# The second block's scan in another order: early context scaling, smaller projections between heads, one Silu per gate

## The edit

- The scaling of the context tokens by the decays (XW) and the multiplications of level 1 move ahead of VectorE's copies of the GLA states; ScalarE empties the turned x before the exponential of the queries and keys.
- The first value tile is projected in two halves of 256 columns, one behind the turned x, one behind level 0. Levels 1 to 6 carry the halves of v's second tile and r's two; level 7 carries the first 256 columns of z. The other three quarters of z come after heads 0, 2 and 4.
- The row products of heads 0 to 2 come during levels 6 and 8, the others right behind a head's product; the decays get a place of their own (in hT), so that they can be made while the levels run.
- r and z are copied out raw, and one Silu over each whole gate follows. The GLA norm's root and scaling move behind the heads' weights; the weights of heads 0 and 1 are made between the two output tiles.

```diff
-        seg = area(14336, 2, 768)
+        seg = (hT[:, 2:5, SEQ:512], hT[:, 5:8, SEQ:512])
...
+            def own_columns(name, t, c):
+
+                w, b = own_weights(name), bank("A")
+                for k in range(KD):
+                    mm = pe.matmul(b[:, 0:SEQ], hT[:, k, t * P:t * P + P], w[:, k, c * SEQ:c * SEQ + SEQ], start=(k == 0), stop=(k == KD - 1))
+                mm.then_inc(S("fullA"), 1)
+
+            def own_half(name, t, b, half):
+
+                w = own_weights(name)
+                for k in range(KH * half, KH * half + KH):
+                    mm = pe.matmul(b[:, :], hT[:, k, t * P:t * P + P], w[:, k, :], start=(k == 0), stop=(k == KD - 1))
+                if half:
+                    mm.then_inc(S("fullA"), 1)
...
+            own_columns("v", 0, 0)
             pe.wait_ge(S("ssd_rows_ready"), due("ssd_rows_ready"))
...
             level(kc, qc, False)
+            own_columns("v", 0, 1)
...
                 level(v[:, 1], v[:, 0], l == 8)
-                next(own)
+                if l < 7:
+                    name, t = (("v", 1), ("r", 0), ("r", 1))[(l - 1) // 2]
+                    if l % 2:
+                        own_bank = bank("A")
+                    own_half(name, t, own_bank, 1 - l % 2)
...
+                if l == 6:
+                    row_out(0)
+                if l == 7:
+                    own_columns("z", 0, 0)
+                if l == 8:
+                    row_out(1)
+                    row_out(2)
...
-            row_out(0)
-            row_out(1)
             pe.wait_ge(S("states_ready"), due("states_ready"))
...
             for h in range(8):
-                if h < 6:
-                    row_out(h + 2)
                 pe.wait_ge(S("w_ready"), due("w_ready"))
...
                 mm.then_inc(S("fullA"), 1)
-                if h in (1, 2):
-                    next(own)
+                if h < 5:
+                    row_out(h + 3)
+                if h in (0, 2, 4):
+                    own_columns("z", (h + 2) // 4, 1 - h // 2 % 2)
...
             dve.wait_ge(S("xs_ready"), due("xs_ready"))
+            for c in range(2):
+                for d in range(2):
...
+                        dve.tensor_tensor(XW[:, 2 * (2 * c + d) + g, :].rearrange("p (h v) -> p h v", h=4),
...
+            dve.memset(flag, 0.0).then_inc(S("xw_ready"), 1)
+            dve.wait_ge(S("xw_ready"), due("xw_ready"))
+            level_ops(1)
             dve.memset(SG, 0.0).then_inc(S("dve_step"), 1)
...
             for t in range(2):
+                head_weights(t)
                 dve.wait_ge(S("fullD"), due("fullD"))
...
             start_norm(8, 128)
-            for h in range(8):
+            dve.wait_ge(S("silu_r_ready"), due("silu_r_ready"))
+            for h in range(2, 8):
                 head_weights(h)
-                if h:
+                if h > 3:
                     continue
...
             act.wait_ge(S("head_cols_ready"), due("head_cols_ready"))
+            act.wait_ge(S("ss_ready"), 1)
             head_exp(0)
+            take_own(silu_z[:, 0, 0:SEQ])
             head_exp(1)
-            root(8)
+            act.activation(silu_r, silu_r, ACT.Silu).then_inc(S("silu_r_ready"), 1)
+            act.wait_ge(S("silu_r_ready"), due("silu_r_ready"))
+            head_exp(2)
             for h in range(8):
-                if h < 6:
-                    head_exp(h + 2)
                 act.wait_ge(S("fullA"), due("fullA"))
...
-                if h in (1, 2):
-                    take_own(silu_z[:, h - 1, :], ACT.Silu)
+                if h < 5:
+                    head_exp(h + 3)
+                if h in (0, 2, 4):
+                    t, c = (h + 2) // 4, 1 - h // 2 % 2
+                    take_own(silu_z[:, t, c * SEQ:c * SEQ + SEQ])
...
+                if h == 5:
+                    act.activation(silu_z, silu_z, ACT.Silu).then_inc(S("silu_z_ready"), 1)
+                    act.wait_ge(S("silu_z_ready"), due("silu_z_ready"))
+                    root(8)
```

More of the change, by code:

```diff
@@ L454, in pe_block2, with own_weights @@
                 dense("DA"[t % 2], t, r, hT)
[L456 to L476, removed]
+            own_slot = {"v": r}
+            def own_weights(name):
+                if name not in own_slot:
+                    own_slot[name] = next_slot()
+                    pe.wait_ge(S(f"slot_landed{own_slot[name]}"), due(f"slot_landed{own_slot[name]}", 16))
+                return slot_view(own_slot[name])
+            def own_columns(name, t, c):
[9 more added lines that the diff above has]
+                    mm.then_inc(S("fullA"), 1)
             pe.wait_ge(S("xbc_ready"), due("xbc_ready"))
@@ L542, in pe_block2, with row_out @@
             mm.then_inc(S("fullD"), 1)
+            def row_out(h):
+                for row in (h, 8 + h):
+                    pe.wait_ge(S("freeA"), due("freeA"))
+                    b = bank_of("A", T.n["freeA"])
+                    pe.matmul(b[:, 0:258], ident[0:16, row:row + 1].to_broadcast([16, P]), cum_s[0:16, 0:258],
+                              start=True, stop=True).then_inc(S("fullA"), 1)
             for l in range(1, 9):
@@ L546, in pe_block2 @@
                 level(v[:, 1], v[:, 0], l == 8)
-                next(own)
+                if l < 7:
[3 more added lines that the diff above has]
+                    own_half(name, t, own_bank, 1 - l % 2)
+                    if t and l % 2 == 0:
+                        release("A")
+                if l == 6:
[5 more added lines that the diff above has]
+                    row_out(2)
                 if l > 1:
@@ L849, in take_level @@
             def take_level(l):
+                both = []
                 for par in range(2):
                     dve.wait_ge(S("fullD"), due("fullD"))
-                    b = bank_of("D", T.n["fullD"])
-                    if par and 0 < l < 7:
-                        level_args(l + 2)
+                    both.append(bank_of("D", T.n["fullD"]))
+                if 0 < l < 7:
+                    level_args(l + 2)
+                for par, b in enumerate(both):
                     if l == 8:
@@ L878, in dve_block2 @@
             dve.wait_ge(S("xs_ready"), due("xs_ready"))
+            for c in range(2):
+                for d in range(2):
+                    at = 160 + 32 * c + 24 * d
+                    for g in range(2):
+                        dve.tensor_tensor(XW[:, 2 * (2 * c + d) + g, :].rearrange("p (h v) -> p h v", h=4),
+                                          XS[:, 2 + c, g * 256:g * 256 + 256].rearrange("p (h v) -> p h v", h=4),
+                                          bc(cols[:, at + 4 * g:at + 4 * g + 4], HD), ALU.mult).then_inc(S("dve_step"), 1)
+                        dve.wait_ge(S("dve_step"), due("dve_step"))
+            dve.memset(flag, 0.0).then_inc(S("xw_ready"), 1)
+            dve.wait_ge(S("xw_ready"), due("xw_ready"))
+            level_ops(1)
             dve.memset(SG, 0.0).then_inc(S("dve_step"), 1)
@@ L905, in dve_block2 @@
                 dve.wait_ge(S("freeD"), due("freeD"))
[L907 to L917, removed]
             take_level(0)
@@ L969, in head_weights @@
                 w = W[:, h % 3, :]
-                s = seg[:, h % 2, :]
+                s = seg[h % 2]
                 products = BC[:, h // 4, :]
[L972 to L978, removed]
+                for out_, src, scalar, by in ((w[:, 0:128], s[:, 0, 0:128], col(0, h), products[:, 0:128]),
+                                              (s[:, 1, 128:256], s[:, 1, 128:256], col(0, 8 + h), BC_back[:, h // 4, 0:128]),
+                                              (w[:, 128:256], s[:, 0, 128:256], col(0, h), products[:, 128:256]),
+                                              (w[:, 256:384], s[:, 2, 0:128], col(1, 8 + h), products[:, 256:384]),
+                                              (w[:, 384:512], s[:, 1, 0:128], col(1, h), products[:, 384:512]),
+                                              (s[:, 2, 128:256], s[:, 2, 128:256], col(1, 8 + h), BC_back[:, h // 4, 128:256])):
+                    dve.scalar_tensor_tensor(out=out_, in0=src, scalar=scalar, in1=by, op0=ALU.mult, op1=ALU.mult).then_inc(S("dve_step"), 1)
                     dve.wait_ge(S("dve_step"), due("dve_step"))
                 w2 = w.rearrange("p (n i) -> p n i", n=4)[:, 0:4:3, :]
-                s2 = s[:, 384:896 - 128].rearrange("p (n i) -> p n i", n=3)[:, 0:3:2, :]
+                s2 = s[:, 1:3, 128:256]
                 dve.tensor_tensor(w2, w2, s2, ALU.add).then_inc(S("w_ready"), 1)
@@ L995, in dve_block2 @@
             start_norm(8, 128)
-            for h in range(8):
+            dve.wait_ge(S("silu_r_ready"), due("silu_r_ready"))
+            for h in range(2, 8):
                 head_weights(h)
-                if h:
+                if h > 3:
                     continue
[L1001 to L1010, removed]
+                o = O[:, h - 2, 0:512]
+                o3 = o.rearrange("p (h v) -> p h v", h=4)
```

(43 more changed lines are left out.)

6 lines of the change are left out of this document (3 added, 3 removed).

## What the kernel has to compute

```python
q, k, v, r, lr, z, xbc, dt_raw = jnp.split(h @ w_in, PROJ_SPLITS, axis=-1)
# GLA, per chunk and direction
decay = jnp.exp(jnp.where(mask, cum[:, :, None] - cum[:, None, :], -jnp.inf))
att   = jnp.einsum("bihk,bjhk,bijhk->bhij", qc, kc, decay)
# SSD, per chunk and direction
lmat   = jnp.exp(jnp.where(mask, seg, -jnp.inf))
scores = jnp.einsum("bihn,bjhn,bijh->bhij", cc, bc, lmat)
intra  = jnp.einsum("bhij,bjhp->bihp", scores, xc * dtc[..., None])
...
o_gla = rms_norm_2(y_gla, gla_norm) * jax.nn.silu(r)
y     = (y_ssd + d_skip[:, None] * xs) * jax.nn.silu(z)
o_ssd = rms_norm_2(y, ssd_norm)
return jnp.concatenate([o_gla, o_ssd], axis=-1) @ w_out
```

## The kernel as it stood

| What | Value |
|---|---|
| Time, median of 3 runs | 2452.9 us (2452.12 to 2455.08) |
| The profiled execution's own time | 2449.76 us |
| Its span in the profile | 2447.8 us |
| PE (TensorE matmul) busy | 2146.5 us, 88% |
| DVE (VectorE) busy | 688.9 us, 28% |
| ACT (ScalarE) busy | 394.3 us, 16% |
| Mean granted TensorE clock | 0.936 |
| HBM traffic | 241 GB/s over the span |
| Chain that ended last | PE 72%, DMA 17%, DVE 6%, ACT 3%, issue 2% |

### Its profile

One profiled execution on the slowest core, in us unless ns is written; L12 is line 12 of the kernel. 1 busy time (PEld: TensorE's weight loads), 2 busy tenths in 40 slices (PEclk: granted clock), 3 DMA queues, 4 the chain that ended last, 5 costly groups with the idle time before them and its releaser, 6 DMA issues.

```text
span 2447.8 us, 21071 instructions
## 1 busy us (share of the span) xinstructions
PE 2146.5 (88%) x8398; PEld 1013.0 (41%) x8398; DVE 688.9 (28%) x1642; ACT 394.3 (16%) x812; POOL 0.2 (0%) x4
## 2 busy tenths in 40 slices
PE   5989899998889897889899887888788897879998
PEld 2445444444323332335444332222223345548873
DVE  2365101145112121233611320111111557531001
ACT  3055100013000000011520110010000232441000
POOL 0000000000000000000000000000000000000000
PEclk9999999999989998989999888999989997879999
DMA  9139613201999999982575359999999320113342
GB/s 350 69 135 363 216 52 95 100 38 69 392 428 430 428 429 428 428 332 79 223 259 167 148 207 422 429 428 428 429 427 423 129 69 4 66 49 123 140 161 77
DMA packets 106411, 591.62 MB, mean 242 GB/s; under 512 B 8151, under 2 KB 12071, under 8 KB 81611
## 3 DMA queue, kind: packets, MB, share of 16 engines
q1 hardware_dynamic: 102720, 585.34, 59.6%
q10 hardware_dynamic: 3595, 4.95, 0.6%
HBM read 589.22 MB, written 1.05 MB: 241 GB/s over the span
## 4 chain that ended last, share of the span: by engine, by line
PE 72%; DMA 17%; DVE 6%; ACT 3%; issue 2%; DVEq 0%; SPq 0%; ACTq 0%
PE bank L1374 23%; PE bank L1703 17%; DMA weight_ring<-in_w_up_e 12%; PE bank L637 6%; PE bank L1323 4%; PE bank L408 3%; PE bank L656 3%; PE bank L1730 3%; DMA arena<-in_w_up_e 3%; PE bank L1340 2%; DMA weight_ring<-in_w_ada 2%; PE bank L1574 2%; PE bank L467 2%; PE bank L1691 2%; PE bank L1621 1%
## 5 line engine op out<-in xcount | busy, mean ns | idle before, releaser
L1703 PE MATMUL bank<-weight_ring,arena 128*64 128x512 f32 (+1 forms) x1664 | 502.6, 651 | 114.7 <-DMA weight_ring<-in_w_up_e 91.2
L1374 PE MATMUL bank<-weight_ring,arena 128*128 128x512 f32 (+1 forms) x1360 | 579.6, 588 | 7.0 <-DVE small L2192 4.3
L1374 PEld LDWEIGHTS bank<-weight_ring,arena 128*128 128x128 f32 x1360 | 260.4, 192 | 320.9 <-issue 309.0
L1703 PEld LDWEIGHTS bank<-weight_ring,arena 128*64 128x64 f32 (+1 forms) x1664 | 146.2, 134 | 379.7 <-issue 374.3
L1703 PE MATMUL bank<-arena 128*64 128x512 f32 (+1 forms) x384 | 184.6, 637 | 19.2 <-DMA weight_ring<-in_w_up_e 14.8
L1323 PE MATMUL bank<-const,arena 128*128 128x128 f32 (+4 forms) x808 | 121.6, 304 | 67.8 <-DVE arena L2045 10.2
L1730 PE MATMUL bank<-weight_ring,arena 128*64 128x512 f32 (+1 forms) x800 | 177.8, 593 | 0.3 <-DMA weight_ring<-in_w_down_e 0.3
L2715 ACT ACTIVATE arena<-bank 64x512 f32<-64x512 f32 (+1 forms) x64 | 37.7, 588 | 768.2 <-PE bank L1703 768.0
L637 PE MATMUL bank<-arena,weight_ring 128*128 128x256 f32 x704 | 154.0, 382 | 1.8 <-DVE small L2192 1.8
L1323 PEld LDWEIGHTS bank<-const,arena 128*128 128x128 f32 (+4 forms) x808 | 105.6, 178 | 119.5 <-issue 65.3
L637 PEld LDWEIGHTS bank<-arena,weight_ring 128*128 128x128 f32 x704 | 134.9, 192 | 20.9 <-DVE small L2192 2.2
(11 more groups left out here) (365 smaller groups left out, 1566.6 us busy)
## 6 DMA issues: line engine op xcount, KB each, us to landing
weight_ring<-in_w_gate_e SPq DMA_DIRECT2D x52, 2048.0 KB, 15.6
weight_ring<-in_w_up_e SPq DMA_DIRECT2D x52, 2048.0 KB, 12.3
weight_ring<-in_w_down_e SPq DMA_DIRECT2D x50, 2048.0 KB, 12.6
weight_ring<-in_w_ada SPq DMA_DIRECT2D x24, 2048.0 KB, 12.5
weight_ring<-in_w_in SPq DMA_DIRECT2D x23, 2048.0 KB, 10.3
arena<-in_w_down_e SPq DMA_DIRECT2D x14, 2048.0 KB, 14.6
arena<-in_w_gate_e SPq DMA_DIRECT2D x12, 2048.0 KB, 15.7
arena<-in_w_up_e SPq DMA_DIRECT2D x12, 2048.0 KB, 14.8
```

The costliest lines, as they stand in the source:

```text
L1374: mm = pe.matmul(b[:, 0:c1 - c0], lhs[:, k, t * P:t * P + P], slot_view(r)[:, k, c0:c1], start=(k == 0), stop=(k == ks - 1))
L1703: mm = pe.matmul(banks_[n][c:c + R, :], xgT[:, KH * half + k, e, 0:R], wide(r)[:, k, n * 512:n * 512 + 512], start=(half == 0 and k == 0), ...
```

## Measured

New time over old: 0.9883, so faster.

The changed kernel takes 2421.48 us (median of 4 runs, 2420.43 to 2430.49) against 2452.76 us before: a ratio of 0.9883, 95% interval 0.9864 to 0.9902, so 31.3 us less by the medians. Three of its four runs lie within 2 us of 2421; the fourth, 2430.49 us, is the profiled one. The same kernel was profiled once more in an execution of 2419.80 us ("the second execution"), so both are shown. One execution of the kernel before in a later round, 3198.22 us at a mean granted clock of 0.644 against 0.93 in its others, is left out of what it would be compared with.

A forecast was written before the change was run, and what follows sets the result against it. The prediction took the second block's scan to be bound by TensorE, VectorE and ScalarE waiting on each other in turn, not by weight transfers. Its terms, 3.5 + 2.5 + 18 + 1 = 25 us, gave 2428 us, range 2420 to 2439.

The forecast's parts named there:

- Early context scaling: Scan, state product: VectorE's context scaling moved into its idle wait starts the state product about 4 us earlier; 3.5 us saved.
- Fewer half projections in the levels: Scan levels, paced by TensorE: six carry a half projection, level seven a quarter, level eight none; 2.5 us saved.
- The heads: Head stretch, 49.0 us: z cut into quarters and two heads' weights made early let engines overlap, leaving 30 to 32; 18 saved.
- Fewer table loads and an early root: ScalarE's table loads reduced and the norm's root taken before the last heads: perhaps 1 us saved.
- TensorE's work and the clock: Head stretch: TensorE's remaining work, without a quarter and some row products, put near 31 us.
- The rival: Between heads, quarters and ScalarE's copies delay exponentials at low clock, and early value columns the context: 2460 us; slower 0.03.

## Afterwards

### Why the prediction was right, and where its steps missed

The forecast was 2428 us, 25 us less, range 2420 to 2439; measured were 2421.5 us and 31.3 us less. The main cause of the outcome is TensorE's idle time in the scan: from the gates' products to the feed-forward part it stood still for 44.5 us before and for 23.4 us after, in both profiled executions, with the same products to do. The rest is clock: those products took 171.4 us at a granted clock of 0.83 before, and 168.1 us at 0.87 or 161.0 us at 0.90 after.

- **Early context scaling, forecast 3.5 us.** The mechanism held: VectorE's 3.64 us moved beside TensorE's state products. With the first value tile back in the levels, so that nothing new stood ahead of it, the state product began 4.7 us earlier than before, where the forecast had said about 4 us; in the changed kernel, where half of that tile stands ahead of it, it began 1.7 and 3.4 us earlier. With the scaling put back late, the kernel gained 25.8 us and not 31.2 us, with 2.7 us more idle time.
- **Fewer half projections in the levels, forecast 2.5 us.** The direction was right, the size too small. From the state product to the first output product the two executions took 3.9 and 5.5 us less than before (57.4 us; 53.5 and 51.8 us). With the first value tile put back into the levels the gain fell by 4.3 us, with 3.3 us more idle time. When z and the order of the heads were put back as well, that tile alone was worth 9.2 us: 20.9 against 11.7 us.
- **The heads, forecast 18 us, and the reason given.** The stretch meant, from the end of the output products to the last head's product, fell from 49.0 to 26.3 and 28.0 us, by 22.7 and 21.0 us, where 30 to 32 us were forecast for its length. The reason given for its idle time was that z's two whole projections stand in front of a head's product. That is the step that missed. The trace of the kernel before speaks against it already: between the first output product and the last head's product TensorE stood idle for 11.9 us, and 7.6 us of it came before the first of the two projections, while VectorE finished the output tiles and made head 0's weights (4.46 us of waiting) and scaled by the GLA norm ahead of head 1's weights (3.16 us). The runs agree. With z in whole tiles and all else changed, the kernel still gained 24.9 us, with 1.0 us more idle time; with the old order of rows, exponentials and weights it gained only 20.1 us, with 6.4 us more idle time; with both put back, 20.9 us. The order is the largest single part, 11.1 us by the medians: with it put back, TensorE waited 4.46 us for the first head's weights, exactly as in the kernel before. The making of two heads' weights beside the output products, which removes this wait, was named in the forecast, but as a help beside the cut. The 3.16 us of the norm were not in it; with z and the order put back and the norm's scaling still late, head 1's product did not wait at all. The cut showed a gain only on top of the new order, and its 6.4 us by the medians lie within the overlap of the intervals. That the size came near is no support for the reason: 18 us was the stretch's length less TensorE's remaining work, whatever the waits were.
- **Fewer table loads and an early root, forecast 1 us.** Right only where it did not matter. With z whole, with the old order or with both, the step from the last head's product to the turn of the outputs took 6.26 us against 7.28 us before, 1.0 us less. In the changed kernel the last heads come sooner, the Silu of z (1.06 us) with its load and the root's load (1.28 us each) stand behind them, and the step took 7.79 us. With Silu at each copy it took 6.27 us, but the total was 0.7 us longer, within the noise. The page "ScalarE: Activation LUTs" of the Trainium skill, section "What ACT_TABLE_LOAD costs", puts a switch of table at about 2.66 us, the load and a drain. This case's trace agrees with the load (1.28 us) and not with the drain: in the kernel before, an activation ended at 2115.79 us, the load ran from 2115.81 us and the exponential began at 2117.10 us, 1.31 us in all, and the measurement decides.
- **TensorE's work and the clock, mis-sized.** The forecast took TensorE's remaining work, from the end of the output products to the last head's, as 31 us. Its own rows give 32.3 us: 37.1 us less one quarter of z (3.65 us) and the one head's row products that left (1.13 us). It was 25.3 and 27.0 us (26.3 and 28.0 us less 1.0 us of idle time each), for 23.35 us of it without a gap at 0.93, where the kernel before had 0.63 to 0.89. That the same products take less time at a higher granted clock was in no term. Over the whole stretch it gave 3.3 us in one execution and 10.4 us in the other, and this is what sets the two apart: 24.5 us of gain in the stretch at 0.87, 31.5 us at 0.90. The page "TensorE: Matmul & The Clock Gate" of the Trainium skill, section "What's actually happening", says that the reduced clock is the default and that activity releases it. The traces agree at the ends only: the value tile, z and the order all put back gave 33.1 us of idle time and 0.83, the changed kernel 23.4 us and 0.90. In between they do not line up: the changed kernel with the same idle time also ran at 0.87, and with the old order and 29.8 us the clock was 0.88.
- **The rival, quarters and early value columns holding up what follows, 2460 us.** It did not come about: TensorE never waited for 23.35 us across the heads, and the state product began earlier than before, though 1.3 to 2.9 us later than without a value half ahead of it.

What stays of the gain with the value tile, z and the order all put back is 11.7 us. The traces place it: 4.4 us lie ahead of the first output product, where the state product begins 4.7 us earlier; 5.8 us from there to the last head's product, of which 3.16 us are the wait of head 1 behind the norm; and 0.9 us behind the last head's product. Left open is what each of these last is worth by itself, as no run undoes the later norm, the raw copies, the early root or VectorE's new order within a level.

### What to carry to other kernels

Where three engines take turns, count one engine's idle time from a fixed product to a fixed product, before and after: here it gave 21.1 us in two executions whose times differed by 10.7 us. Then list that engine's waits in order of time and name what the engine it waited for was doing: here 7.6 of 11.9 us lay ahead of the large pieces that were blamed. Make the first items of a loop that consumes another engine's results while something else still runs, and only then cut the large pieces between them; with the old order the cut bought nothing (2432.5 us with it and without). Undoing one part of a change prices that part only in the company of the others: the value tile cost 4.3 us alone and 9.2 us with two more parts undone.

### What the runs showed of the hardware

The granted clock is not fixed by the program. Two executions of the changed kernel had the same idle time, to 0.1 us, but busy times of 168.1 and 161.0 us: the first four output products took 2.00 us in one and 1.06 us in the other, and the pair behind them 0.43 and 0.22 us. Of the kernel's eight runs six lay between 2419.8 and 2422.2 us and two at 2430.5 and 2432.9 us. A single profile can thus sit 9 us beside the median, which is more than most parts of this change are worth.
